# Recurrent mixer: the triangular inverse grown once and transposed, key and query in one product, another key norm, the gate product moved

**Trace summary.** How to read it: one execution, slowest core, us unless ns; L and a number is a source line. 1 busy time by engine, 2 the same in 40 slices (tenths; PEclk the granted TensorE clock), 3 DMA queues, 4 the chain that set the end, 5 groups by cost and what they waited for, 6 DMA issues and landing times.

```text
span 1785.6 us, 37847 instructions
## 1 busy us (share of the span) xinstructions
PE 1701.8 (95%) x16127; PEld 1595.9 (89%) x16127; DVE 1317.5 (74%) x1897; ACT 884.5 (50%) x1251; POOL 20.9 (1%) x62
## 2 busy tenths in 40 slices
PE   7999889999999987799999998999999999999998
PEld 6998789999987866689999997999999998999998
DVE  6897886899764857568897567599957977857553
ACT  3765764445423242344444565444445768645442
POOL 4000000000000000000000000000000000000000
PEclk8999999999999999999999998999999999999999
DMA  9563565899823400048998351399973632548651
GB/s 331 165 189 131 159 221 188 302 337 335 319 66 119 133 27 5 3 142 302 337 347 310 119 164 50 121 338 356 333 276 119 186 116 77 172 147 290 188 194 68
DMA packets 217801, 347.41 MB, mean 195 GB/s; under 512 B 8416, under 2 KB 175024, under 8 KB 217632
## 3 DMA queue, kind: packets, MB, share of 16 engines
q1 hardware_dynamic: 215856, 344.22, 56.9%
q10 hardware_dynamic: 1648, 0.43, 0.1%
q0 software_dynamic: 128, 0.33, 0.1%
HBM read 343.91 MB, written 1.05 MB: 193 GB/s over the span
## 4 chain that ended last, share of the span: by engine, by line
PE 65%; DVE 12%; DMA 12%; ACT 5%; issue 5%; ACTq 0%; DVEq 0%
PE psum_acc L441 24%; PE psum_dve L441 20%; PE psum_act L441 20%; DMA ring<-in_ffn_w_dram 11%; DVE w_lo L1322 4%; DVE arena L1293 2%; ACT w_hi L1851 2%; DVE arena L1433 1%; PE psum_act L444 1%; DVE arena L1597 1%; ACT g_hi L1890 1%; PE psum_dve L444 1%; DMA arena<-in_ada_b_dram 1%; DVE arena L1461 0%; DVE arena L1499 0%
## 5 line engine op out<-in xcount | busy, mean ns | idle before, releaser
L1322 DVE TENSOR_TENSOR w_lo<-ring,w_hi 128x1024 fp32r<-128x1024 f32 x432 | 518.1, 1222 | 192.6 <-ACT w_hi L1851 189.1
L1851 ACT ACTIVATE w_hi<-ring 128x1024 fp32r<-128x1024 f32 x432 | 458.4, 1061 | 386.7 <-DMA ring<-in_ffn_w_dram 242.8
L441 PE MATMUL psum_dve<-h_lo,w_hi 128*128 128x256 f32 x1216 | 332.3, 280 | 0.0
L441 PE MATMUL psum_act<-h_lo,w_hi 128*128 128x256 f32 x960 | 257.6, 280 | 0.0
L1293 DVE SCALAR_TENSOR_TENSOR arena<-ring,vcol,arena 128x512 f32<-128x512 f32 x336 | 239.1, 748 | 4.2 <-DMA ring<-in_ada_w_dram 0.7
L441 PEld LDWEIGHTS psum_dve<-h_lo,w_hi 128*128 128x128 f32 x1216 | 225.6, 188 | 0.1
L441 PE MATMUL psum_acc<-g_hi,w_hi 128*128 128x256 f32 x704 | 201.4, 286 | 0.4 <-DVE w_lo L1322 0.4
L441 PE MATMUL psum_dve<-h_hi_ffn,w_hi 128*128 128x256 f32 x704 | 196.1, 280 | 3.2 <-DVE w_lo L1322 3.2
L441 PE MATMUL psum_acc<-g_hi,w_lo 128*128 128x256 f32 x704 | 197.6, 281 | 0.0
L441 PE MATMUL psum_acc<-g_lo,w_hi 128*128 128x256 f32 x704 | 197.6, 281 | 0.0
L441 PE MATMUL psum_dve<-h_hi_ffn,w_lo 128*128 128x256 f32 x704 | 195.9, 280 | 0.0
(11 more groups left out here) (319 smaller groups left out, 3364.8 us busy)
## 6 DMA issues: line engine op xcount, KB each, us to landing
ring<-in_ffn_w_dram SPq DMA_DIRECT2D x132, 1024.0 KB, 7.3
ring<-in_ada_w_dram SPq DMA_DIRECT2D x96, 1024.0 KB, 7.2
ring<-in_m_in_w_dram SPq DMA_DIRECT2D x48, 1024.0 KB, 5.4
ring<-in_m_out_w_dram SPq DMA_DIRECT2D x16, 1024.0 KB, 4.9
ring<-in_r_w_rkv_dram SPq DMA_DIRECT2D x12, 1024.0 KB, 5.4
ring<-in_f_qkvf_w_dram SPq DMA_DIRECT2D x12, 1024.0 KB, 5.2
ring<-in_r_out_w_dram SPq DMA_DIRECT2D x4, 1024.0 KB, 5.0
ring<-in_f_out_w_dram SPq DMA_DIRECT2D x4, 1024.0 KB, 4.9
```

The lines of the kernel that those rows point to most:

```text
L441: return nc.tensor.matmul(o, l, r, start=start, stop=stop, skip_group_check=True)
L1322: tell(V.tensor_tensor(o, raw, hi, ALU.subtract), split_ready, hold=False)
L1851: tell(A(o, raw, ACT.Copy), hi_ready)
```

**Old kernel.**

| | before |
|---|---|
| time, median of 3 runs | 1776.16 us (1771.45 to 1786.87) |
| profiled execution | 1787.37 us, span 1785.6 us |
| PE busy | 1701.8 us (95%) |
| PEld busy | 1595.9 us (89%) |
| DVE busy | 1317.5 us (74%) |
| ACT busy | 884.5 us (50%) |
| chain that ended last | PE 65%, DVE 12%, DMA 12%, ACT 5%, issue 5% |

**Reference program.**

```python
def rwkv7_mixer(h, mix, w_rkv, ...):
    dx = jnp.pad(h, ((0, 0), (1, 0), (0, 0)))[:, :-1] - h
    xs = h[None] + dx[None] * mix[:, None, None, :]
    r, k, v = jnp.einsum('nbsd,nde->nbse', xs[:3], w_rkv)
    ...
    g = jax.nn.sigmoid(xs[5] @ g1) @ g2
    kk = heads(k * k_k)
    kk = kk / jnp.maximum(jnp.linalg.norm(kk, axis=-1, keepdims=True), 1e-12)
    ...
    def step(state, inp):
        r_t, w_t, k_t, v_t, kk_t, bb_t = inp
        sa = jnp.einsum('bhij,bhj->bhi', state, -kk_t)
        state = (state * w_t[:, :, None, :] + sa[..., None] * bb_t[:, :, None, :]
                 + v_t[..., None] * k_t[:, :, None, :])
        return state, jnp.einsum('bhij,bhj->bhi', state, r_t)
    ...
    y = ((y - mu) * lax.rsqrt(var + R_GN_EPS)).reshape(b, s, d) * lnx_w + lnx_b
    y = y + bonus.reshape(b, s, d)
    return (y * g) @ out_w
```

**Modification.** In the inverse, `r_X` is no longer grown by a product of its own: each level transposes `r_Z` on TensorE (eight 128x128 transposes per pair) and ScalarE copies it out. VectorE applies the level's mask to the product as it reads it, in place of making masked matrices ahead. The products' order of banks and halves differs. Key and query lie apart by a fixed distance, so one product with a two-part pattern (`both`) replaces two Gram products; half of these, the transposes, the bonus and the values' products now stand between a level's `product` and `grow` (`beside`). The key's norm goes by Ln and Exp on ScalarE in place of a square root, a maximum and a reciprocal over the whole tile. The gate product is issued in four pieces between the last chunk products and the group norm's sums, read by ScalarE into a buffer. In layer 0 four loads of `ada_w` are queued three places later; the transposes that end a row sum of these weights stand one step later in the projections; and six more small products run at the start.

```diff
-                    if l == 0 and i < 4:
-                        load_ada(0, 16 + i)
+                    if l == 0 and 3 <= i < 7:
+                        load_ada(0, 13 + i)
...
+                if k - 2 in parts:
+                    rows_as_columns()
                 if k in parts:
                     part_as_rows(*parts[k])
-                if k - 1 in parts:
-                    rows_as_columns()
...
+                    note("ksum")
                     for j in range(4):
                         pe.wait_ge(r_a2p, j + 1)
-                        b = open_bank("act")
-                        close_bank("act", mm(b[:, :], halves[:, :], arena[:, 4096 + NB * j:4096 + NB * (j + 1)]))
+                        b = open_bank("dve")
+                        close_bank("dve", mm(b[:, :], halves[:, :], arena[:, 4096 + NB * j:4096 + NB * (j + 1)]))
...
+                def both(pair, lh):
+
+                    n = jobs["aux"]
+                    pe.wait_ge(aux_free, n)
+                    for e in range(8):
+                        k, tt = 4 * pair + e // 2, e % 2
+                        for q in range(2):
+                            b = psum_acc[(n + 2 * (e // 4) + q) % 4]
+                            for par in range(2):
+                                c = tokens(2 * tt + par)
+                                o = b[half(par), e % 4 * P:(e % 4 + 1) * P].rearrange("p (a d) -> p a d", a=2)
+                                last = mm(o, lh[half(q), k, c], r_key_query[half(q), :, k * S + c.start:k * S + c.stop])
+                            if e % 4 == 3:
+                                close_aux(last)
...
-                def product(pair, lv):
-                    pe.wait_ge(ns_ready, 2 * lv + pair + 1)
-                    read_out("dve", zj[pair])
-                    pj[pair] = crossed("act", pair, r_Ns, lambda pr, E: r_Z[pr, E, :])
-                    mark[("product", pair, lv)] = jobs["act"]
-
-                def grow(pair, lv):
-                    read_out("act", pj[pair])
-                    if pair in xj:
-                        pe.wait_ge(aux_free, xj[pair])
-                    zj[pair] = uncrossed("dve", pair, r_X, lambda pr, E: r_P[pr, E, :])
-                    if lv < 5:
-                        xj[pair] = each("aux", pair, r_P, lambda pr, E: r_X[pr, E, :])
...
+                def product(lv, pair):
+
+                    if lv == 1:
+                        read_out("act", N_read[pair])
+                        pe.wait_ge(inverse_ready, 2 * pair + 2)
+                    else:
+                        pe.wait_ge(aux_free, grown[pair])
+                    for h in range(2):
+                        b = open_bank("dve")
+                        for i in range(8):
+                            for odd in range(2):
+                                E = 16 * pair + 2 * i + odd
+                                last = mm(b[half(odd), i * CH:(i + 1) * CH], r_N[half(h), E, :], r_Z[half(h), E, :])
+                        P_read[pair] = close_bank("dve", last)
+                    for s in range(2):
+                        b = open_bank("act")
+                        for m in range(4):
+                            E = 8 * (2 * pair + s) + 2 * m
+                            last = tr(b[:, m * P:(m + 1) * P], r_Z[:, E:E + 2, :].rearrange("p e d -> p (e d)"))
+                        X_read[pair] = close_bank("act", last)
+
+                def grow(lv, pair):
+
+                    read_out("dve", P_read[pair])
+                    read_out("act", X_read[pair])
+                    for odd in range(2):
+                        b = open_aux()
+                        for i in range(8):
+                            for h in range(2):
+                                last = mm(b[half(h), i * CH:(i + 1) * CH], r_X[half(odd), 16 * pair + 2 * i + h, :],
+                                          r_P[half(odd), 16 * pair + 8 * h + i, :])
+                        grown[pair] = close_aux(last)
+
+                def beside(lv):
+
+                    if lv < 3:
+                        both(lv - 1, Ki)
+                    elif lv == 3:
+                        each("act", 0, r_before, value)
+                        each("act", 1, r_before, value)
+                    else:
+                        turned(r_k if lv == 4 else r_s)
+                        bonus(2 * lv - 8)
+                        bonus(2 * lv - 7)
...
                 pe.wait_ge(r_v2p, 2)
-                mark["N", 0] = gram("act", 0, KKd, Bi)
-                mk = [gram("aux", 0, Ki, KKd)]
-                mark["N", 1] = gram("act", 1, KKd, Bi)
-                mk.append(gram("aux", 1, Ki, KKd))
+                both(0, Bi)
+                N_read[0] = gram("act", 0, KKd, Bi)
                 turned(r_v)
-                flip(0)
+                both(1, Bi)
+                N_read[1] = gram("act", 1, KKd, Bi)
                 turned(r_xsA)
-                flip(1)
-                for pair in range(2):
-                    cross(pair)
-                    bonus(2 * pair)
-                    bonus(2 * pair + 1)
-                    pe.wait_ge(aux_free, mk[pair])
-                    each("act", pair, r_before, value)
-                for pair in range(2):
-                    gram("aux", pair, Bi, Rd)
-                for pair, src in ((0, r_k), (1, r_s)):
-                    turned(src)
-                    gram("aux", pair, Ki, Rd)
-                product(0, 1)
                 for lv in range(1, 6):
-                    if lv > 1:
-                        grow(1, lv - 1)
-                    product(1, lv)
-                    grow(0, lv)
-                    if lv < 5:
-                        product(0, lv + 1)
-                grow(1, 5)
+                    product(lv, 0)
+                    product(lv, 1)
+                    beside(lv)
+                    grow(lv, 0)
+                    grow(lv, 1)
...
+                def gate_pair(j):
+
+                    b = open_bank("act")
+                    cc = [slice((2 * j + u) * P, (2 * j + u + 1) * P) for u in range(2)]
+                    for u in range(2):
+                        mm(b[:, u * S:(u + 1) * S], slot(n)[:, 0:1024][:, cc[u]], r_hgS[:, 0, :], True, False)
+                        last = mm(b[:, u * S:(u + 1) * S], slot(n)[0:32, 1024:2048][:, cc[u]], r_hgS[0:32, 1, :], False, True)
+                    mark["gate", j] = close_bank("act", last)
                 read_out("dve", shifted - 1)
                 close_two("dve", *outer(open_two("dve"), (1, 2)))
+                gate_pair(0)
                 pe.wait_ge(aux_free, third)
                 read_out("dve", shifted)
                 b = open_bank("dve")
                 close_bank("dve", outer((b,), (3,))[0])
+                gate_pair(1)
                 pe.wait_ge(aux_free, jobs["aux"])
                 note("gn")
-                all_read_out()
+                read_out("dve", jobs["dve"])
                 for j in range(4):
                     b = open_bank("dve")
                     close_bank("dve", mm(b[:, :], halves[:, :], arena[:, 12288 + NB * j:12288 + NB * (j + 1)]))
+                    if j % 2:
+                        gate_pair(2 + j // 2)
+                freed(("g2",), "act")
                 for j in range(4):
                     pe.wait_ge(r_a2p, 4 + j + 1)
                     b = open_bank("act")
                     close_bank("act", mm(b[:, :], halves[:, :], arena[:, NB * j:NB * (j + 1)]))
-                n = arrive(pe, ("g2",))
-                mark["gate"] = jobs["dve"]
-                for j in range(4):
-                    b = open_bank("dve")
-                    for u in range(2):
-                        cc = slice((2 * j + u) * P, (2 * j + u + 1) * P)
-                        mm(b[:, u * S:(u + 1) * S], slot(n)[:, 0:1024][:, cc], r_hgS[:, 0, :], True, False)
-                        last = mm(b[:, u * S:(u + 1) * S], slot(n)[0:32, 1024:2048][:, cc], r_hgS[0:32, 1, :], False, True)
-                    close_bank("dve", last)
-                freed(("g2",), "dve")
...
-                dve.wait_ge(r_a2v, 5)
-                tell(V.tensor_scalar(flat(r_xsB), flat(r_xsB), 1e-12, None, ALU.max))
-                tell(V.reciprocal(flat(r_xsB), flat(r_xsB)))
-                tell(V.tensor_tensor(flat(r_xsA), flat(r_xsA), flat(r_xsB), ALU.mult))
+                for j in range(4):
+                    b = take()
+                    give(V.tensor_scalar(flat(r_xsB[:, 2 * j:2 * j + 2, :]), b[:, :], 1e-24, None, ALU.max))
+                for j in range(4):
+                    dve.wait_ge(r_a2v, 2 + j)
+                    v = flat(r_xsA[:, 2 * j:2 * j + 2, :])
+                    tell(V.tensor_tensor(v, v, flat(r_xsB[:, 2 * j:2 * j + 2, :]), ALU.mult))
...
+                def product(lv, pair):
+                    for h in range(2):
+                        b = take()
+                        give(V.tensor_tensor(unit(r_P, 2 * pair + h), blocks(b), every(level[:, lv, :]), ALU.mult))
+
```

(218 more changed lines are left out.)

4 lines of the change are left out of this document (1 added, 3 removed).

**After the run.** The kernel now needs 1.0% less time.

The changed kernel takes 1760.37 us (median of 6 runs, 1757.0 to 1763.02), the kernel before 1776.36 us (median of 6, 1771.45 to 1786.87). The ratio is 0.9895, with a 95% interval of 0.9873 to 0.9917: about 1% faster. The two medians by themselves give 0.9910, which lies inside this interval; so the gain is 16.0 us by the medians and 18.7 us by the ratio.

The account below looks back on a forecast made before the run. TensorE was taken to set the end in the recurrent mixer, stalling on short round trips through VectorE and ScalarE. Gains of 10, 3, 2, 3 and about 0 sum to 18 us, giving 1758; predicted 1759 us, 1748 to 1771.

Parts of the forecast that it names:

- The inverse: Recurrent mixer, first Gram product to last level: 89 us falls to about 79 as TensorE's waits are filled; gain 10 us.
- The strongest rival: Inverse levels: products sharing row halves don't overlap, product and growth double, 34 us more, near 1792; slower by over 1%: 0.06.
- The later weight loads: First layer's ada loads queued later: about 0, together with the six extra products.
- The row transposes one step later: Projections: saves most of the 5.6 us TensorE waited for copied rows, partly paid back waiting for weights; 3 us.
- The gate product: Mixer, behind the norm: its 9.83 us on the chain move into earlier, shorter gaps, delaying chunk products and norm sums; 3 us.
- The key's norm: Mixer: Ln and Exp save the 1.28 us table load on the chain and a little more; reciprocal not on it; 2 us.
- The six extra products at the start: Kernel start: six more products, about 0, together with the later ada loads.

**Why the prediction was right in its sum and wrong in half of its terms.**

The forecast was 1759 us, from a sum of 18 us under the old time, 10 of them from the inverse. Measured were 1760.37 against 1776.36. The main cause of the outcome is the inverse stage of the recurrent mixer: from its first Gram product to its last level it took 88.7 and 90.2 us in the two traces with the old code, and 79.2 us in every trace that kept the new order. The mixer's part of the change alone made the kernel 10.3 us faster (interval 5.9 to 14.6). The second cause, which the forecast priced at nothing, is the four weight loads of the first layer queued three places later: the output projection there fell from 60.6 to 53.9 us with all edits outside the mixer, and 5.3 of these 6.7 us came back when the loads alone were put back.

**The inverse, forecast 10, right in size; one part of the reason was wrong.** The forecast put the stage at 79 us: 77 of work for TensorE, priced by durations of the old products, and 2 of waits, since VectorE makes no masked matrices any more and other work fills the rest. The stage took 79.2, but TensorE was busy for 73.0 us of it: the work was priced 4 us too high and the waits as much too low, so that the closeness is in part luck. The waits did go: TensorE was busy 37.24 of 52.65 us in the old levels, and 62.24 of 66.90 in the new ones with side work among them (key-and-query products, transposes, values and bonus). But side work doesn't fill the levels' waits. With that work put ahead of the levels, the five bare levels took 44.0 us with TensorE busy 44.0, so they have no waits left to fill; the other pair's product covers each read by VectorE and ScalarE. The levels by themselves are thus 8.6 us shorter than the old ones, most of the stage's gain. It is the rest that needs cover: the first Gram products and the side work, with no levels among them, took 41.3 us with TensorE idle for 10.0 and its clock at half for part of that (0.51 granted over 14 us), where the old order took 36.2. Whether the levels lost their waits because VectorE makes no masked matrices or because of the products' new order, no run separates.

**The strongest rival, products that share row halves don't overlap (34 us), did not occur.** It would have doubled the time of every product and growth in the levels (3.52 us a pair and level by the forecast's prices, which makes 35). 64 instructions that take turns on two column halves of the same rows took 1.84 to 1.91 us, those on two diagonal quarters 1.76 before. The Trainium skill, "TensorE: Matmul & The Clock Gate", section "The mechanism", says that a weight load overlaps running products only when the row group differs. No cost of that kind shows at this size: 1.84 against 1.76 us; and in the bare levels, where neighbouring products share their rows, weight loads were busy 41.65 of the 44.00 us in which products ran without a gap.

**The later weight loads, forecast 0, the term that failed most.** The forecast put them at nothing and gave no reason. Each load also brings four operations to VectorE, 2.86 us in all, and at the head of the first layer's output projection VectorE makes both the projection's inputs and the low parts of its weights. With the four loads alone put back TensorE was busy 33.54 of the 38 us at the head of the projection, against 38.00 in the kernel after, and the projection took 59.2 us in place of 53.9. In whole times that step is 4 us (0.9918 of the old time against 0.9895), within the intervals. The edits outside the mixer were together worth 8.2 us (interval 4.1 to 12.1).

**The row transposes one step later, forecast 3.** They were to save TensorE's wait for the row sums that ScalarE copies out. This wait was 5.6 us in the trace before, 2.1 us in the other trace with the old order of rows, and at most 0.5 us in the six traces with the new one: it went, but its size differs between executions. No run had this edit alone; what it is worth is open. With the loads put back and this edit kept the projection still lost its 5 us, and the kernel took 0.9918 of the old time, against 0.9942 with every edit outside the mixer taken back: 4 us, within the intervals.

**The gate product, forecast 3, measured nothing.** The forecast was that its four pieces, moved ahead of the norm, would delay the chunk products and the norm's sums and still save 3 of its 9.83 us. It was right on the delay, too mild in how much: from the last level to the first output product the old code took 54.3 us, the new one 53.6, and 53.5 with the gate put back behind the norm. It was not foreseen that the gap would move. In its old place the gate product ran while ScalarE and VectorE turned the norm's sums into the output products' inputs (VectorE was busy for 7.49 of its 9.8 us with the gate put back); with it gone TensorE ran nothing for 3.7 us ahead of the output projection, its clock fell to half there, and the output products took 26.5 us in place of 24.4. With the gate put back they took 24.4 at full clock, and the whole kernel 1761.26 us, no different from 1760.37. By the traces the move costs some 2 us, which the times are too uncertain to show.

**The key's norm, forecast 2.** From the mixer's first product to the first Gram product the traces have 112.4 us with the old norm and 111.7 to 111.9 with the new one, so about 0.6. The reciprocal of 12.95 us left VectorE, and as forecast it was not on the path.

**The six extra products at the start, forecast 0, right.** With 20 in place of 26 the kernel took 1757.85 us, no slower.

So the forecast hit by errors that cancel, which is luck: the gate and the norm were sized too high by 4 us or more, the row transposes by up to 3 more, the loads too low by about 5.

**What to carry to other kernels.**

Price a moved load by the work that it brings to the engine that consumes it, at the place where it lands: here each load's 2.86 us on VectorE, ahead of weight casts that TensorE waited for, made a plain change of queue order worth about 5 us of that projection. Two independent halves that alternate can hide each other's reads completely, as the bare new levels did (44.0 of 44.0 us busy); alternating isn't enough, since the old levels alternated too and left TensorE idle for 15 of 52.65 us. Other work among such levels is then for that work's own waits. Filling a gap ahead of a dense stretch pays only if no new gap opens behind it, since that one can cost clock as well as time.

**What the runs showed of the hardware.**

The time to the end of the first weight cast varied from 34.3 to 38.5 us over the eight traces, between kernels whose start is the same or differs by six products, and it was longest where TensorE's clock was at half longest: granted 0.60 over 22 to 39 us in one trace, 1.00 in another. Windows (length, then busy and count of PE, PEld, DVE, ACT and POOL, then clock, DMA share, GB/s) of the old kernel with only the edits outside the mixer:

```profile
22.00:39.00 17.00, 14.74 (x89) 11.94 (x88) 15.15 (x26) 10.59 (x23) 1.06 (x4) 1.00 1.07 370
```

The kernel before, over the same stretch:

```profile
22.00:39.00 17.00, 16.86 (x70) 14.37 (x70) 11.12 (x18) 8.25 (x18) 1.43 (x5) 0.60 1.07 371
```

The Trainium skill, "TensorE: Matmul & The Clock Gate", section "What's actually happening", says that how many products run slow at a kernel's start differs from run to run; these traces agree: with the same start, the clock over 22 to 39 us was 0.91 in the kernel after and 0.70 in the one with the gate put back. The pair of one trace before and one after would have put 3.5 us of start down to the change.

The half clock at the mixer's output products, in contrast, follows the code: it appeared in all five traces with the gate moved, where TensorE had run nothing for 3.74 us just ahead (25.7 to 26.7 us for these products), and in none of the three with the gate behind the norm, where the gap was 0.15 us (24.4 us).
